# The second norm's row tiles transposed by DMA instead of by TensorE

**Profiler page.** The page is one execution under the profiler, slowest core; times in us unless marked ns, Lnnn a source line. Parts: engine busy times, 40 slices in busy tenths (PEclk is TensorE's granted clock), DMA queues, the critical chain, the costliest instruction groups (busy, mean ns, idle before and its releaser), DMA issues.

```text
span 972.3 us, 15604 instructions; the slowest of 8 cores (967.7 to 972.3 us)
## 1 busy us (share of the span) xinstructions
PE 918.2 (94%) x5332; PEld 473.9 (49%) x5332; DVE 378.0 (39%) x633; ACT 322.1 (33%) x553; POOL 275.3 (28%) x276
## 2 busy tenths in 40 slices
PE   1499999999999999999999999999999999999996
PEld 0264555444555555555555544554445544455442
DVE  0366665424333222245532244223442234322476
ACT  1154674676322222225553200332003310033332
POOL 1123341623344344343333300232002310032243
PEclk9999999999999999999999999999999999999998
DMA  8527236903294122234050130402204040130134
GB/s 163 173 67 190 78 85 116 174 1 48 42 246 74 28 44 45 44 93 146 2 109 1 22 66 1 87 1 45 42 1 88 1 81 7 24 64 1 44 152 174
DMA packets 16109, 69.70 MB, mean 72 GB/s; under 512 B 1935, under 2 KB 2958, under 8 KB 12192
## 3 DMA queue, kind: packets, MB, share of 16 engines
q0 software_dynamic: 5472, 35.65, 21.4%
q1 hardware_dynamic: 10560, 33.05, 9.6%
HBM read 94.24 MB, written 10.22 MB: 107 GB/s over the span
## 4 chain that ended last, share of the span: by engine, by line
PE 89%; DMA 4%; DVE 2%; ACT 2%; issue 1%; POOL 0%; DVEq 0%; SPq 0%; POOLq 0%; ACTq 0%
PE bank L344 87%; DMA X<-x 3%; PE bank L347 2%; DMA CR<-ck 1%; DVE X L362 1%; ACT X L350 1%; ACT L350 1%; ACT fA L350 0%; DVE stats L559 0%; DVE X L359 0%; POOL stats L353 0%; ACT hT L366 0%; DVEq L128 0%; ACT CR L350 0%; SPq L156 0%
## 5 line engine op out<-in xcount | busy, mean ns | idle before, releaser
L344 PE MATMUL bank<-hT,slot 128*128 128x436 bf16 (+3 forms) x2480 | 466.6, 347 | 4.9 <-DVE hT L368 2.0
L344 PEld LDWEIGHTS bank<-hT,slot 128*128 128x128 bf16 x2480 | 238.8, 98 | 218.1 <-issue 8.7
L344 PE MATMUL bank<-slot,CR 128*128 128x512 bf16 (+1 forms) x1376 | 298.6, 378 | 0.0
L350 ACT ACTIVATE fA<-bank 128x436 f32<-128x436 f32 (+2 forms) x215 | 116.0, 544 | 337.6 <-PE bank L344 324.9
L344 PEld LDWEIGHTS bank<-slot,CR 128*128 128x128 bf16 x1376 | 134.0, 98 | 157.1
L362 DVE SCALAR_TENSOR_TENSOR X<-bank,stats,X 128x512 f32<-128x512 f32 x136 | 102.1, 750 | 119.8 <-PE bank L344 119.8
L350 ACT ACTIVATE fW<-bank 128x436 f32<-128x436 f32 (+2 forms) x103 | 54.6, 533 | 166.3 <-PE bank L344 161.4
L353 POOL TENSOR_TENSOR CR<-fA 128x436 bf16<-128x436 f32 (+1 forms) x69 | 66.5, 964 | 108.5 <-ACT fA L350 104.6
L353 POOL TENSOR_TENSOR stats<-stats,cstt 128x1 f32<-128x1 f32 (+3 forms) x32 | 39.7, 1240 | 137.4 <-DVE stats L359 95.3
L353 DVE TENSOR_TENSOR CR<-fA 128x436 bf16<-128x436 f32 (+1 forms) x51 | 31.2, 612 | 115.1 <-ACT fA L350 115.1
L353 DVE TENSOR_TENSOR fA<-bank,fA 128x436 f32<-128x436 f32 (+1 forms) x77 | 42.8, 604 | 78.4 <-PE bank L344 75.2
(11 more groups left out here) (95 smaller groups left out, 521.2 us busy)
## 6 DMA issues: line engine op xcount, KB each, us to landing
slot<-wpk POOLq DMA_DIRECT2D x30, 1024.0 KB, 13.0
X<-x SPq DMA_DIRECT2D x34, 512.0 KB, 7.1
y<-hT SPq DMA_DIRECT2D x17, 512.0 KB, 2.6
CR<-ck POOLq DMA_DIRECT2D x4, 512.0 KB, 9.6
CR<-cv POOLq DMA_DIRECT2D x4, 512.0 KB, 12.3
CR<-mem SPq DMA_DIRECT2D x2, 512.0 KB, 9.0
gb<-gvec SPq DMA_DIRECT2D x2, 512.0 KB, 9.9
fW<-wst SPq DMA_DIRECT2D x2, 256.0 KB, 9.5
```

Source lines behind the costliest of these rows:

```text
L344: s.op("pe", lambda e: e.matmul(out, lhsT=lhsT, rhs=rhs, start=start, stop=stop), R_, W_)
L350: s.op("act", lambda e: e.activation(out=out, in_=in_, func=func, **kw), R_, W_)
```

**Old kernel.**

| | before |
|---|---|
| median of 3 runs | 973.82 us (973.73 to 1088.67) |
| profiled execution, slowest core | span 972.3 us |
| PE busy | 918.2 us, 94% of the span |
| DVE / ACT / POOL busy | 39% / 33% / 28% |
| share of the chain that ended last | PE 89%, DMA 4%, DVE 2%, ACT 2% |
| line 347 (TensorE transposes) in that chain | 2% |
| granted TensorE clock, mean by core | 0.995 to 0.997 |
| DMA | 69.70 MB moved by the queues, mean 72 GB/s |

**Reference program.**

```python
x = x + (g_a * a + g_b * b + g_c * c) @ w_o
# channel mixer: squared-ReLU MLP
h2 = rmsnorm(x, g_ffn)
x = x + jnp.square(jax.nn.relu(h2 @ w_up)) @ w_down   # w_up 1024 x 4096
```

**Patch.** The scaled tile is handed to the SP queue right after it is written, as one transposing DMA from `fA[i]` to the column block of `hT`; the eight transposes, the PSUM bank and the ScalarE copy go, and with them the two late calls in the up projection. The transfer reads `fA[i]`, so whoever writes that buffer next waits for it, and its end is what the up projection waits for.

```diff
                         owner, n = op.dma
-                        for (o_ap, i_ap) in op.fn:
-                            eng.dma_start(out=o_ap, in_=i_ap).then_inc(owner.sem, 16)
+                        for pair in op.fn:
+                            if len(pair) == 3:
+                                eng.dma_start_transpose(out=pair[0], in_=pair[1]).then_inc(owner.sem, 16)
+                            else:
+                                eng.dma_start(out=pair[0], in_=pair[1]).then_inc(owner.sem, 16)
...
-            xn_of[t] = (xg16, xh_b + [fA_b[i]])
+            s.dma("sp", [(hT[:, :, t * 128:(t + 1) * 128], xg16, True)], reads=xh_b + [fA_b[i]], writes=[hT_b[t]], owner=hT_b[t])
 
         for t in range(NT):
             WO(t)
-            if t >= 2:
-                trans(t - 2, hT, [hT_b[t - 2]], (t - 2) * 128, "act")
...
                     UPF(g, si, f)
-                    if g == 0 and si == 0 and f in (0, 1):
-                        trans(15 + f, hT, [hT_b[15 + f]], (15 + f) * 128, "act")
```

**Forecast.** TensorE was taken to bound the kernel where the change acts; removing 17 times 0.45 us of transposes, 7.7 us, with copy and transfers hidden, gave 973.8 - 7.7 = 966.1 us. Predicted: 966 us, between 964 and 1030 us.

**Effect.** Faster: a run takes 0.71% less time than it did.

| | before | after |
|---|---|---|
| median of 4 runs | 973.78 us | 966.75 us (966.68 to 967.26) |
| ratio, 95% interval | | 0.9929 [0.9914, 0.9944] |
| span of the slowest core | 972.3 us | 965.1 us |
| PE busy | 918.2 us | 910.6 us |

The kernel is 7.0 us faster between the medians, 7.2 us between the two profiled spans, and TensorE's busy time fell by 7.6 us. Some executions of a kernel fall into a slower state, as the one of 1088.67 us before the change; ratios and their intervals are taken over the others.

What follows compares the result with a forecast made beforehand.

Steps and rivals of the forecast that it cites:

- 17 pieces of 0.45 us: Output projection: eight transposes per row tile leave TensorE's unbroken chain, 7.7 us in all, shortening the end by as much.
- The ScalarE copy was hidden: Output projection: the ScalarE copy of 1.0 us per tile goes too, but was hidden, so it adds no gain.
- About 3 us per transfer: Output projection: likeliest price of each 256 KB transposing transfer, since plain copies of twice that size land in 2.6 us.
- a total of 76 us: From about 433 to 509 us: time for all 17 transfers, 4.5 us each; above that each further microsecond costs 17.
- The slow case that it feared: Transfers at 6.5 us each: last lands near 543 us, TensorE waits 34 us, about 1000 us; slower by over 2%: 0.36.
- The deadline: Up projection: eighth ReLU result reuses the last transfer's source buffer; eight PSUM banks let PE run until about 509 us.

**Why the prediction was right.**

It said 966 us, between 964 and 1030 us; measured were 966.75 us.

**The main cause: TensorE lost 7.65 us of transposes from the chain.** The prediction read 17 pieces of 0.45 us off the chain of the kernel before and took the whole as the gain. Measured were 7.0 us between the medians and 7.2 us between the spans; the interval of the ratio is 5.5 to 8.4 us. Leaving the transposes out altogether, by TensorE and by DMA, gave 0.9925 of the kernel before [0.9903, 0.9946], against 0.9929 for the change: as little as the transposes can cost, they cost after the change. Putting TensorE's transposes back beside the transfers took the whole gain away and more (978.68 us); the excess is a wait of those transposes for a tile that the first transfer held up, 3.20 us, and the slower matmuls behind it.

**"The ScalarE copy was hidden" held.** The kernel before without its 17 copies took 1.0003 [0.9992, 1.0013] of its time, though ScalarE was 15.1 us less busy.

**"About 3 us per transfer" was right for a transfer without other traffic and wrong for the two that mattered.** The prediction took the price from plain copies of 512 KB that landed in 2.6 us. The median from issue to landing was 3.1 us, but the first took 19.1 us behind the loads of `X` and the last 16.1 us beside two weight loads. The prediction reckoned with one price for all 17 and a total of 76 us, so it looked for danger in a slow transfer; the danger was in one delayed by other traffic. The slow case that it feared, 6.5 us for each transfer, did not come.

The Trainium skill, VectorE: DVE Perf Modes, section "The three transpose paths", gives 1309 ns for a 128x128 bf16 transpose by DMA. Eight such blocks one after another would be an estimated 10.5 us for a tile; here a 128x1024 tile landed in 3.1 us, so the page's figure does not add up block by block.

**The deadline was the right one, and it was met by about 4 us.** The prediction named the eighth ReLU result, which reuses the buffer of the last transfer, and set 509 us as the time by which that transfer must have landed. It landed at 503.2 us. In the trace after, the up projection starts at 485.2 us, and TensorE wants the PSUM bank of that result again fifteen groups of 1.47 us later, at an estimated 507.3 us, so 509 us was nearly 2 us too late. The prediction counted from a stage that ends near 488 us; the stage's last matmuls ended at 491.9 us before the change and at 485.2 us after it. That the last transfer, 13 us slower than the median, still landed in time was luck: the prediction had not foreseen such a delay, and the margin was those 4 us. That the deadline is real was shown by starting the ring of buffers for the ReLU results at `fA[0]`: the first result then waits for the last transfer, TensorE stands still for 7.27 us, then runs 4.3 us at a granted clock of 0.51, the 1.2 GHz level, and the kernel takes 977.37 us, slower than before the change. With the same ring and the two weight loads issued 13 us later the last transfer landed in 4.1 us and the time was 967.39 us.

The stage's last matmuls, from the chain of the kernel before (start us, us, what):

```profile
488.40 3.45 PE bank L344 x16
```

The Trainium skill, DMA: Bandwidth & Descriptors, section "Issuing engines are not separate DMA queues", says that transfers started by different engines share the same 16 DMA engines and interleave. The trace agrees: with the ring started at `fA[0]`, the last transfer on SP's queue took 16.6 us beside GpSimd's two loads and 4.1 us with the loads issued later.

The lower end of the range, 964 us, lay 2 us below what removing 7.7 us can give; the upper end, 1030 us, allowed for a transfer price that no row of the profile bounded.

**What to carry to other kernels.**

Where the matmul engine was never idle, the work taken out of its stream came back nearly in full (7.0 of 7.65 us), and the copies on an engine with slack came back as nothing: read the gain off the chain, not off the sum of the busy times. When work moves to DMA, look for what waits for the end of each transfer, the reuse of its source buffer as much as its reader, and for which other transfers are in the air at that moment; the median to landing says little about the one that a buffer waits for. A printed releaser that had long been done, or that the program does not make the instruction wait for, points to another semaphore of the same wait.

**What was not expected of the hardware.**

- Both stalls of TensorE cost more than their length. After 7.27 us of waiting (the ring started at `fA[0]`) the granted clock was 0.51 for 4.3 us, another 2.2 us; after 3.20 us of waiting (TensorE's transposes put back beside the transfers) the next 24 instructions took 5.46 us instead of 3.90 us, with a granted clock of 0.50 between 456 and 458 us.
- The median transposing transfer of a 128x1024 bf16 tile landed in 3.1 us, little more than the 2.7 us of a plain copy of 512 KB.
- The issue of the first transposing transfer held SP's queue for 14.6 us while the loads of `X` were under way, against a median of 1.2 us.

The rows for the last two points, from the view of tile `hT` of the kernel after (min/median/max ns, first and last start us; the times to landing count the 17 copies of `y` as well):

```profile
L157 SPq DMA_TRANSPOSE hT<-fA x17: 1215/1218/14630, 432.7 to 487.1; - x17
...
DMA to landing us min/median/max: 2.7/3.0/19.1
```
